# A first modulation strip on TensorE, a signal of its own for x, and other orders in the banded attention

### Which function is being tuned?

```python
c_act = jax.nn.silu(c)
for l in range(DEPTH):
    mod = c_act @ mod_w[l] + mod_b[l]                  # 1024 -> 6 x 1024
    sh1, sc1, g1, sh2, sc2, g2 = jnp.split(mod, 6, axis=-1)
    h = rmsnorm(x, norm_g[l, 0]) * (1.0 + sc1) + sh1
    y = gla_mixer(h, ...) if l == 0 else swa_sink_attention(h, ...)
    x = x + g1 * y
    h = rmsnorm(x, norm_g[l, 1]) * (1.0 + sc2) + sh2
    y = peer(h, ...)                                   # experts: the two large tables
    x = x + g2 * y

def swa_sink_attention(...):                           # 16 heads of 64, window 128, blocks of 128
    s = where(mask, q @ k_band.T * 64 ** -0.5, -inf)
    m = maximum(max(s), sink); p = exp(s - m)
    o = (p / (sum(p) + exp(sink - m))) @ v_band
    return o @ w_out
```

### What does the change do?

The first strip's chunks are multiplied on TensorE as they land (the chunk as weights, `c_act` as a moving tensor of one column, summed over chunks in PSUM); VectorE begins with the normalization as soon as x has landed, and then makes the second strip. The places of the first strip are given free by TensorE's reads. After the turns of x, 24 products of the identity with itself are put on TensorE. The strips after the second are not loaded before six chunks of the second are used. In the banded attention the diagonal for the gate `g1_1`, one side chunk and the copies of the turned k move in VectorE's order, and the copies of the first tile's probabilities go ahead of the last half of the second tile's logits. The copy of x to HBM goes in halves of a row.

```diff
-            sp.dma_start(x[:, :, :], io["x"]).then_inc(inputs_landed, 16)
+            sp.dma_start(x[:, :, :], io["x"]).then_inc(x_landed, 16)
...
-                    if s:
-                        eng.wait_ge(first_mod_used, (s - 1) * DC + k + 1)
+                    if s == 1:
+                        eng.wait_ge(first_read, k + 1)
+                    elif s:
+                        eng.wait_ge(first_mod_used, max((s - 2) * DC + k + 1, 6))
...
+        def first_products_tensor(t, bank):
+
+            t.wait_ge(*when("c_act"))
+            for k in range(DC):
+                t.eng.wait_ge(first_mod_landed[0][k], 16)
+                for j in range(8):
+                    ins = nc.tensor.matmul(ps[:, bank, j:j + 1], first_mod[:, k, j * P:(j + 1) * P], c_act[:, k:k + 1],
+                                           start=(k == j == 0), stop=(k == DC - 1), skip_group_check=True)
+                ins.then_inc(first_read, 1)
+            free[bank] = []
...
-        KEEP_BUSY = {"n2_0": 8, "n1_1": 16, "n2_1": 9, "m1": 32, "m2_0": 12, "m1_1": 7, "m2_1": 9,
+        KEEP_BUSY = {"n1": 24, "n2_0": 8, "n1_1": 16, "n2_1": 9, "m1": 32, "m2_0": 12, "m1_1": 7, "m2_1": 9,
...
+            parts = [(0, 0), (0, 1), (1, 0), (1, 1)]
+            for i, part in parts[:ahead]:
                 logits(i, part)
                 maxima(i, part)
             probT_vector(v, at_, 0)
+            for i, part in parts[ahead:]:
+                logits(i, part)
+                maxima(i, part)
             shares(0)
...
-            row_from_col(v, "g1_1", modc[:, PLACE[MOD1[1] + G1], :], 5, "V")
             for b in range(5, 8):
                 less_splits_vector(v, "swa_q", b, b + 1)
                 side_chunks_vector(v, "swa", b - 1, b)
-            side_chunks_vector(v, "swa", 7, 9)
+            row_from_col(v, "g1_1", modc[:, PLACE[MOD1[1] + G1], :], 5, "V")
+            side_chunks_vector(v, "swa", 7, 8)
+            turned_vector(v, "swa_k", kT_s, bank=4, chunks=2)
             for i in range(NT):
                 v.wait_ge(*when(f"swa_q.out{2 + i}"))
                 rope_vector(v, q_s3[i], i, ROT1, 0, rope_tmp)
...
-            turned_vector(v, "swa_k", kT_s, bank=4, chunks=2)
...
-                           [lambda: None,
+                           [lambda: side_chunks_vector(v, "swa", 8, 9),
...
+                           ahead=3)
...
                     for nb in range(2):
                         g.wait_ge(*when(f"{('gla_out', 'swa_out')[l]}.x{i}{nb}"))
-                    pool.dma_start(io["x_kept"][:, i, :], x[:, i, :]).then_inc(x_kept, 16)
+                        pool.dma_start(io["x_kept"][:, i, half(nb)], x[:, i, half(nb)]).then_inc(x_kept, 16)
...
+            act.wait_ge(x_landed, 16)
+            norm_scalar(a, "n1", [])
             act.wait_ge(inputs_landed, ALL_INPUTS)
-            norm_scalar(a, "n1", [])
             gla_scalar(a)
...
-            first_mod_vector(v, (0,))
+            v.eng.wait_ge(x_landed, 16)
             norm_first_vector(v, "n1")
             first_mod_vector(v, (1,))
+            v.eng.wait_ge(inputs_landed, ALL_INPUTS)
...
+            first_products_tensor(t, 4)
             norm_tensor(t, "n1")
-            first_mod_tensor(t, (0, 1), 4)
+            keep_busy_tensor(t, "n1", 5)
+            first_mod_tensor(t, (1,), 4, 1)
             gla_tensor(t)
```

More of the change, by code:

```diff
@@ L251, in build @@
         first_mod_landed = [[sem(f"first_mod_landed_{q}{k}") for k in range(DC)] for q in ("scalar", "gpsimd")]
-        first_mod_used = sem("first_mod_used")
+        first_mod_used, first_read, x_landed = sem("first_mod_used"), sem("first_mod_read"), sem("x_landed")
         mod_landed = [sem("mod_landed0"), sem("mod_landed1")]
@@ L316, in load_inputs_sync @@
             sp.dma_start(gla_ng, io["rows"][0, ROWS["gla_norm"]:ROWS["gla_norm"] + DV].partition_broadcast(P)).then_inc(inputs_landed, 16)
-        ALL_INPUTS = 8 * 16
+        ALL_INPUTS = 7 * 16
         def col(name, i=0):
@@ L344, in first_chunk_vector @@
             if k == 0:
-                if s in (2, 3):
-                    v.wait_ge(*when(f"first_strip{s - 2}.sum"))
+                if s == 3:
+                    v.wait_ge(*when("first_strip1.sum"))
                 ins = nc.vector.tensor_scalar(acc, w, c_act[:, 0:1], None, ALU.mult)
             else:
-                v.eng.wait_ge(first_mod_used, s * DC + k)
+                v.eng.wait_ge(first_mod_used, (s - 1) * DC + k)
                 ins = nc.vector.scalar_tensor_tensor(out=acc, in0=w, scalar=c_act[:, k:k + 1], in1=acc,
@@ L359, in first_mod_store @@
         def first_mod_store(v, strips, bank):
+            if strips[0] == 0:
+                v.eng.wait_ge(first_read, DC)
             v.wait_ge(*when(f"first_strip{strips[-1]}.sum"))
@@ L371, in strip_sum_tensor, with first_mod_tensor @@
             return last
-        def first_mod_tensor(t, strips, bank):
+        def first_products_tensor(t, bank):
[7 more added lines that the diff above has]
+            free[bank] = []
+        def first_mod_tensor(t, strips, bank, at=0):
             for mark in free[bank]:
                 t.wait_ge(*when(mark))
-            for n, s in enumerate(strips):
-                t.eng.wait_ge(first_mod_used, (s + 1) * DC)
+            for n, s in enumerate(strips, at):
+                t.eng.wait_ge(first_mod_used, s * DC)
                 strip_sum_tensor(first_acc[s], bank, 8 * n) \
@@ L1100, in gla_tensor @@
         def gla_tensor(t):
+            t.eng.wait_ge(inputs_landed, ALL_INPUTS)
             for mark in free[4]:
@@ L1572, in peer_score_scalar @@
                              lambda: split_hi_scalar(a, f"peer_q{l}", 0, 0, 0))
-            a.wait_ge(x_kept, 32 * (l + 1))
+            a.wait_ge(x_kept, 64 * (l + 1))
             for c in range(DC):
@@ L2096, in build, with softmax_vector @@
         MX, NM, DEN, RD, EX = range(5)
-        def softmax_vector(v, at_, dst, scale, mask, sinks, in_waits):
+        def softmax_vector(v, at_, dst, scale, mask, sinks, in_waits, ahead=4):
             nm, H = at_.name, at_.heads
@@ L2137, in shares @@
                 nc.vector.reciprocal(st[:, RD, 0:H], st[:, DEN, 0:H]).then_inc(vector_steps, v.step())
-            for i, part in ((0, 0), (0, 1), (1, 0), (1, 1)):
+            parts = [(0, 0), (0, 1), (1, 0), (1, 1)]
+            for i, part in parts[:ahead]:
                 logits(i, part)
@@ L2295, in swa_vector @@
                            rows[:, ROWS["sinks"]:ROWS["sinks"] + SWA_H],
-                           [lambda: None,
+                           [lambda: side_chunks_vector(v, "swa", 8, 9),
                             lambda: side_chunks_vector(v, "swa", 9, 10),
-                            lambda: less_splits_vector(v, "swa_out", 0, 1), lambda: less_splits_vector(v, "swa_out", 1, 2)])
+                            lambda: less_splits_vector(v, "swa_out", 0, 1), lambda: less_splits_vector(v, "swa_out", 1, 2)],
+                           ahead=3)
             turned_lo_vector(v, "swa_o", yT_lo, swa_y, bank=4)
@@ L3027, in _ @@
                 pool.wait_ge(lo_free, TILE0[f"v{l}"] + 2 + (LAYER + NT * D) // SEQ)
-                pool.wait_ge(x_kept, 32 * (l + 1))
+                pool.wait_ge(x_kept, 64 * (l + 1))
                 for i in range(NT):
```

### Where does the old version spend its time?

One profiled execution on the slowest core, in us unless ns is written; L12 is line 12 of the kernel. 1 busy time (PEld: TensorE's weight loads), 2 busy tenths in 40 slices (PEclk: granted clock), 3 DMA queues, 4 the chain that ended last, 5 costly groups with the idle time before them and its releaser, 6 DMA issues.

```text
span 2685.8 us, 49507 instructions
## 1 busy us (share of the span) xinstructions
PE 2580.2 (96%) x17564; PEld 2253.9 (84%) x17564; DVE 2113.9 (79%) x3580; ACT 1215.1 (45%) x1760; POOL 461.2 (17%) x365
## 2 busy tenths in 40 slices
PE   5999999999999999899999999999999999999998
PEld 4879999888877877799998888778888799767986
DVE  6787997887898768867978888998777877657754
ACT  3444444554434445444444554434445454324543
POOL 1104992000000100006990000000011000100000
PEclk8999999999999999899999999999999999999999
DMA  8655555454567877354555555567786556854454
GB/s 310 249 187 159 178 176 172 163 168 161 170 214 230 286 251 249 123 175 160 177 176 172 164 165 167 187 225 261 263 281 249 191 190 200 294 206 163 158 183 146
DMA packets 147628, 536.92 MB, mean 200 GB/s; under 512 B 16784, under 2 KB 17168, under 8 KB 147232
## 3 DMA queue, kind: packets, MB, share of 16 engines
q1 hardware_dynamic: 115088, 417.08, 46.5%
q0 software_dynamic: 31104, 113.26, 12.3%
q10 hardware_dynamic: 1296, 4.72, 0.5%
HBM read 531.85 MB, written 3.15 MB: 199 GB/s over the span
## 4 chain that ended last, share of the span: by engine, by line
PE 78%; DVE 9%; issue 4%; POOL 3%; DMA 2%; ACT 2%; DVEq 0%; ACTq 0%; SPq 0%; POOLq 0%
PE ps L1933 20%; PE ps L1504 9%; PE ps L2646 7%; PE ps L716 6%; PE ps L1478 6%; PE ps L1430 5%; PE ps L1508 5%; PE ps L2628 4%; PE ps L1482 3%; POOL split_lo L1555 3%; PE ps L1891 3%; PE ps L2632 2%; DVE split_lo L1567 2%; DMA ring<-in_stream 1%; PE ps L369 1%
## 5 line engine op out<-in xcount | busy, mean ns | idle before, releaser
L1542 ACT ACTIVATE split_hi<-ring 128x1024 fp32r<-128x1024 f32 x764 | 805.3, 1056 | 773.5 <-PE ps L1482 202.3
L1567 DVE TENSOR_TENSOR split_lo<-ring,split_hi 128x1024 fp32r<-128x1024 f32 x576 | 703.2, 1221 | 202.5 <-ACT split_hi L1542 201.9
L1555 POOL TENSOR_TENSOR split_lo<-ring,split_hi 128x1024 fp32r<-128x1024 f32 x128 | 342.7, 2695 | 155.6 <-ACT split_hi L1542 155.2
L1539 ACT ACTIVATE gate_hi<-gate 128x256 fp32r x256 | 106.9, 418 | 442.3 <-PE ps L1933 442.3
L1933 PE MATMUL ps<-split_hi,gate_hi 128*128 128x512 f32 x1024 | 285.9, 400 | 1.0 <-ACT split_hi L1542 0.5
L1933 PE MATMUL ps<-split_hi,gate_lo 128*128 128x512 f32 x1024 | 277.8, 392 | 1.8 <-DVE gate_lo L1565 1.7
L1933 PE MATMUL ps<-split_lo,gate_hi 128*128 128x512 f32 x1024 | 276.8, 391 | 0.0
L1478 PE MATMUL ps<-h_parts,split_hi 128*128 128x256 f32 x2048 | 266.8, 283 | 0.0
L1504 PE MATMUL ps<-h_parts,split_hi 128*128 128x512 f32 x1024 | 261.2, 397 | 0.0
L1478 PEld LDWEIGHTS ps<-h_parts,split_hi 128*128 128x128 f32 x2048 | 254.9, 192 | 0.0
L386 POOL DMA_DIRECT2D mod_w<-in_mod x96 | 51.0, 531 | 1141.4 <-ACT gate L1608 418.3
(11 more groups left out here) (399 smaller groups left out, 4018.3 us busy)
## 6 DMA issues: line engine op xcount, KB each, us to landing
ring<-in_stream SPq DMA_DIRECT2D x782, 512.0 KB, 4.3
mod_w<-in_mod POOLq DMA_DIRECT2D x96, 512.0 KB, 4.8
small<-in_mod POOLq DMA_DIRECT2D x80, 512.0 KB, 5.8
gate<-in_mod POOLq DMA_DIRECT2D x32, 512.0 KB, 7.0
gate<-in_mod ACTq DMA_DIRECT2D x8, 512.0 KB, 11.6
gate<-in_mod SPq DMA_DIRECT2D x8, 512.0 KB, 10.2
x_kept<-x POOLq DMA_DIRECT2D x4, 512.0 KB, 3.6
gate<-x_kept POOLq DMA_DIRECT2D x4, 512.0 KB, 8.2
```

The costliest lines, as they stand in the source:

```text
L1542: nc.scalar.activation(split_hi[:, e, :], ring[:, slot, e * D:(e + 1) * D], ACT.Copy).then_inc(hi_made, 1)
L1555: nc.gpsimd.tensor_tensor(split_lo[:, e, :], ring[:, slot, e * D:(e + 1) * D], split_hi[:, e, :].bitcast(F32), ALU.subtract).then_inc(lo_m ...
L1567: nc.vector.tensor_tensor(split_lo[:, e, :], ring[:, (START[name] + j) % RING, e * D:(e + 1) * D], split_hi[:, e, :].bitcast(F32), ALU.sub ...
```

### How fast was the old version?

| | |
|---|---|
| median of 3 runs | 2687.52 us (2685.39 to 2694.27) |
| the profiled execution: its own time, its span | 2687.45 us, 2685.8 us |
| TensorE (PE) busy | 2580.2 us, 96% of the span |
| VectorE (DVE) busy | 2113.9 us, 79% |
| ScalarE (ACT) busy | 1215.1 us, 45% |
| PE's share of the chain that ended last | 78% |
| PE busy in the first of 40 slices (67 us), in the slice from 1074 us | 5 tenths, 8 tenths |
| ScalarE's wait for the copy of x to HBM ahead of the first expert layer | 2.5 us, once |

### What did the forecast say?

TensorE was taken to bound the kernel almost everywhere. Start +2, attention -6 and halved copies of x -1 us were summed as about 5 to 6 us faster than the median before: 2681.5 us, range 2672 to 2689.

### Faster or slower?

About level: a run takes 0.3% more time than it did.

| | before | after |
|---|---|---|
| median of 19 runs each, on the same chips | 2684.09 us (2677.56 to 2694.27) | 2692.49 us (2685.91 to 2701.51) |
| after / before, 95% interval | | 1.003 (1.002 to 1.004) |
| the profiled execution: its own time, its span | 2687.45 us, 2685.8 us | 2692.17 us, 2690.6 us |

The kernel is slower, by 8.4 us between the medians; the interval of the ratio makes that 5 to 11 us.

The account below looks back on a forecast made before the run.

Parts of the forecast that it names:

- three terms: Whole kernel: start about 2 us lost, banded attention 6 us saved, halved copies of x 1 us saved.
- The bound: Whole kernel: TensorE bounds it almost everywhere, so a shifted start or closed attention gap reaches the end nearly whole.
- The clock in the first strip: Start: one-column products run three chunks at full clock until about 14.3 us, five at 3.58 us each, ending near 32.
- From the turns to the second strip's sum: Start: 16 turns and 24 identity products 9.4 us, some 1.5 more, sum 2.1; done about 45, 7 us later.
- Net: about 2 us lost: Start: second strip's sum 7 us later, less about 2.5 us in gate projection and perhaps 2.5 in first projections.
- 5 us back from a warmer clock: After the second strip's sum: about 2.5 of the gate projection's 6.26 us saved, perhaps 2.5 in the first projections.
- The attention, 6 us saved: Banded attention: copies about 5 us earlier cut the 6.98 us values' wait; with the shorter way to q, 6 us saved.
- 2 us from the shorter way to the turned q: Banded attention: a shorter way to the turned q saves about 2 us, counted within the 6.
- The halved copy of x, 1 us saved: Halved copies of x may save 1 us of ScalarE's single wait of 2.5 us.
- The strongest way to the other side: Start: strip and identity products at half clock lose 13 us, later exponentials return most attention gain: 2696 us; slower 0.08.

### Why was the prediction wrong?

The forecast was 2681.5 us (2672 to 2689), 5 to 6 us faster than the 2687.52 us that three runs gave; its three terms add up to 5 us, which would be 2682.5. The kernel took 2692.49 us, slower than before by 0.3% (0.2% to 0.4%). The start was to lose 2 us and lost about 12; the attention and the halved copy of x were to save 7 and saved about 4, which is not clear of noise.

**The main cause.** The first modulation strip, multiplied on TensorE as products of one column, ran at half clock: 27.44 us for 128 instructions, 214 ns each, where VectorE had followed the landing chunks and ended 13.4 us earlier. The chunks' places were given free that much later, so the DMA engines moved 155 to 169 GB/s from 24 to 34 us (410 before), the second strip and the first weight slab came late, and the store of the two strips moved from 38.80 to 50.79 us. With the start alone changed the kernel took 1.0045 of before (1.003 to 1.0061), about 12 us more; with the attention and the copy of x alone changed 0.9985 (0.9968 to 1.0002). With only 36 of the 64 products made the first projection came 15.5 us earlier. With the second strip in places of its own it came 7.8 us earlier, so about two thirds of its delay of 11.6 us went through the loads. At the 1.84 us per chunk that the products took at full clock, the strip would have taken 14.7 us and ended near 22, where VectorE ended it; this is an estimate, as no run kept the clock up through the strip.

Point by point:

- *The bound.* That a shift of TensorE's start reaches the end nearly whole held: with the start alone changed TensorE was 11.3 us behind at 60 us, 11.4 at 960 and 11.65 at the end. In between, from 1072 to 1800 us, it was 7.6 to 8.2 behind, so a single pair of profiles does not show it at every place.
- *The clock in the first strip.* Forecast: three chunks until 14.3 us at full clock, five at half, an end near 32. No chunk ran at full clock; the end was at 34.92. For the full clock at the start the forecast gave no row. The granted clock does stand at 1.00 from 0 us on in the stretches before, but that is only the value filled in ahead of the first recorded change, a rise at 28.27 us before and at 39.46 after. The durations say so too: the 16 turns of x took 3.77 us before, 236 ns each, the 16 turns of q in the kernel after, at full clock, 1.94 us, 121 ns each. The turns of x had been at half clock. The 2.10 us that the forecast took for a chunk at full clock also began at half clock, as that sum ran across the rise; the second strip's sum after the change took 1.84. With identity products ahead of them, the one-column products took 115 ns at a granted 1.00 and 213 ns at 0.50, which settles that the clock is the reason. The Trainium skill, "TensorE: Matmul & The Clock Gate", section "What's actually happening", states that the throttled state is the default one and that activity releases it; the traces here agree on the default, with 236 ns for the first turns after 24 us of idling, while 27.44 us full of one-column products released nothing and the identity products behind them did.
- *From the turns to the second strip's sum.* Forecast: 9.4 us and some 1.5 more, the sum done at about 45. Turns and identity products took 9.6 us, from 34.78 to 44.34, and the sum ended at 46.02. The end was met within 1 us in part by luck: the strip ended 2.9 us later than forecast, and turns and identity products (24 products, two instructions each, 127 ns an instruction) took 1.3 us less than the 10.9 of the forecast.
- *The step that failed: from that sum to the projections, "Net: about 2 us lost".* The forecast let the projection follow the sum as before and counted 5 us back from a warmer clock. It left out what the slow reads do to the loads. The store waited 4.8 us, from 46.02 to 50.79, where it had waited 0.7, behind the splits of a slab that landed at 46.04 in place of 34.00. TensorE idled 5.93 us, fell back to half clock at 49.7 us, and the gate projection took 5.86 us, 0.4 less than before and not 2.5. The first projections gave back 1.6 us, not 2.5. In place of 2 us the start lost 10.05 by the two profiles, and 11.3 with the start alone changed. With places of its own for the second strip, what the forecast had left out was taken away, and its numbers nearly came out: the sum ended 7.0 us later than before (forecast 7), the gate projection took 3.68 us, 2.6 less than before (forecast 2.5), and TensorE was 2.2 us behind at 80 us (forecast 2). The Trainium skill, "Trainium Kernel Development and Optimization", section "Key Constraints", says that transfers issued from different engines' queues share the same 16 DMA engines and interleave. The trace agrees: from 38 to 42 us these engines were full (busy share 1.01, 404 GB/s) with the third strip, issued by GpSimd, and the ring's slabs, issued by SyncE, and VectorE waited 6.54 us for the second strip's last chunk.
- *The attention, 6 us saved.* In the kernel after, the earlier copies worked as forecast: the wait ahead of the first tile's values went from 6.98 to 3.39 us, and from the turns of q to the values it took 18.94 us in place of 23.10. With the attention and the copy of x alone changed the wait fell to 1.4 us, and yet that way took 23.08 us, because the scores ran at a granted clock of 0.56 and took 14.64 us in place of 10.67. So in one of two traces 4.2 us were earned and in the other nothing. The "2 us from the shorter way to the turned q" were 0.6, and the scores' wait, 1.52 us in place of 0.90, gave them back; with the old orders and the start alone changed the turns of q waited 3.53 us, so even these 0.6 are hardly the change's. The rotation of q began 0.15 us after TensorE's last work before the change and 0.12 after it: ahead of it the diagonal and the copies of the turned k took the place of the side chunk that had moved away. What the forecast did not price, the moved diagonal, saved 1.2 us by the pairing of TensorE's instructions, where its waits for the splits ahead of the turns went from 1.4 to 0.6 us; with the start alone changed they stayed at 1.4. The timed gain, 0.15%, has an interval that ends just beyond none.
- *The halved copy of x, 1 us saved.* ScalarE's wait in the first expert layer was 2.5 us before, 2.7 after and 2.5 with the attention and the copy of x alone changed. Nothing was saved there.
- *The strongest way to the other side.* It named a first strip at half clock from the outset and a start that loses 13 us, which is what happened, but for the identity products, in which the clock rose; it also had the attention's later exponentials return most of its gain, which the kernel after does not show: there TensorE gained 5.4 us from 1072 to 1140 us. It had been given too small a chance.

### What carries over to other kernels?

Before moving work to an idle engine, price it at the rate which that engine has when it comes out of idleness, and check a clock column against the durations beside it, above all ahead of its first change. A product that reads a buffer holds that buffer: when a slower engine takes over the reads, follow the place to the next load, that load to what shares the DMA engines with it, and from there to whatever stands ahead of the wanted step in another engine's order. A wait that shrinks is no gain by itself: measure the way around it, from the work ahead of the wait to the work behind it.

### What did the runs show of the hardware?

- TensorE was full of one-column products for 27.4 us and stayed at half clock throughout, 214 ns each. The turns behind them still took 228 ns (3.65 us for 16). The clock rose, as the first recorded change, at 39.46 us, 1.2 us into the identity products; these took 127 ns each on average, and 115 with the second strip in places of its own.
- The granted clock ahead of the first recorded change reads 1.00, though the durations there are those of half clock (214 to 236 ns an instruction).
- With four identity products (8 instructions, 1.14 us at full clock) between the chunks the clock still fell ahead of the third chunk, and stayed at 0.50 through the remaining six.
- The sum of the second strip, the same kind of products right behind the identity products, took 1.84 us at full clock; before the change, after 4.64 us of idling, 3.58.
- The same 96 score instructions took 10.20, 10.67 and 14.64 us in three traces, at a mean granted clock of 0.83, 0.79 and 0.56 in their stretches.
- Two kernels with the same second block can differ by several microseconds there in one pair of profiles (6 us here), by where half-clock stretches fall. A difference of 0.3% needs timed runs, and local gains need TensorE's instructions paired.
